# Expert stages: eight and nine weight slots in one cycle in place of six, one of them lent from another buffer

## The edit

The extra slots become five in layer 0 and six in layer 1. In layer 1 one of the six is the first 4096 floats of the second half of `kept`, and five are allocated. The loads of an expert layer take the three ring slots and the extra ones in one cycle of eight or nine, and no longer move the ring's pointer on. The order of the loads, their sizes and the engines' instructions stay as they are.

```diff
+MOST_EXTRA = 6
+
 class Ring:
@@
-        self.extra = None
-        self.arrived = [nc.alloc_semaphore(name=f"weights_arrived_{s}") for s in range(2 * slots)]
-        self.used = [nc.alloc_semaphore(name=f"weights_used_{s}") for s in range(2 * slots)]
+        self.extra = []
+        self.arrived = [nc.alloc_semaphore(name=f"weights_arrived_{s}") for s in range(slots + MOST_EXTRA)]
+        self.used = [nc.alloc_semaphore(name=f"weights_used_{s}") for s in range(slots + MOST_EXTRA)]
...
-    def plan(self, name, source, wide=False, slot=None):
+    def plan(self, name, source, slot=None):
 
         n = len(self.loads)
         if slot is None:
             slot = self.next
             self.next = (slot + 1) % self.slots
-        if wide:
-            if self.wide % (2 * self.slots) >= self.slots:
-                slot += self.slots
-            self.wide += 1
...
     def place(self, slot):
-        return self.buf[:, slot, :] if slot < self.slots else self.extra[:, slot - self.slots, :]
+        return self.buf[:, slot, :] if slot < self.slots else self.extra[slot - self.slots]
@@
-            if (before is not None and before > end) or (slot >= self.slots and self.extra is None):
+            if (before is not None and before > end) or slot - self.slots >= len(self.extra):
                 break
@@
+EXPERT_SLOTS = (5, 6)
@@
     def experts(layer):
         ring.plan(f"router{layer}", by_k(dram["router_w"][layer], 0, NE))
-        for e, part in expert_order():
-            ring.plan(f"moe{layer}_{e}_{part}", expert_load(core, layer, e, part), wide=True)
+        slots = [(ring.next + n) % ring.slots for n in range(ring.slots)]
+        slots += [ring.slots + n for n in range(EXPERT_SLOTS[layer])]
+        for n, (e, part) in enumerate(expert_order()):
+            ring.plan(f"moe{layer}_{e}_{part}", expert_load(core, layer, e, part), slot=slots[n % len(slots)])
@@
-def moe_layer(core, layer, tiles, hT):
+def moe_layer(core, layer, tiles, hT, lent=()):
@@
-        core.ring.extra = core.sb(own, "weight_ring_extra", core.ring.slots, SLOT)
+        more = core.sb(own, "weight_ring_extra", EXPERT_SLOTS[layer] - len(lent), SLOT)
+        core.ring.extra = [more[:, n, :] for n in range(EXPERT_SLOTS[layer] - len(lent))] + list(lent)
@@
-        core.ring.extra = None
+        core.ring.extra = []
@@
-            moe_layer(core, 1, list(range(TC, TT)), kept[:, 0:TX * D].rearrange("p (k n) -> p k n", k=KT))
+            moe_layer(core, 1, list(range(TC, TT)), kept[:, 0:TX * D].rearrange("p (k n) -> p k n", k=KT),
+                      [kept[:, TX * D:TX * D + SLOT]])
```

More of the change, by code:

```diff
@@ L88, in __init__ @@
         self.buf = ctx.enter_context(nc.sbuf_tensor("weight_ring", [P, slots, SLOT], F32))
-        self.extra = None
-        self.arrived = [nc.alloc_semaphore(name=f"weights_arrived_{s}") for s in range(2 * slots)]
-        self.used = [nc.alloc_semaphore(name=f"weights_used_{s}") for s in range(2 * slots)]
+        self.extra = []
+        self.arrived = [nc.alloc_semaphore(name=f"weights_arrived_{s}") for s in range(slots + MOST_EXTRA)]
+        self.used = [nc.alloc_semaphore(name=f"weights_used_{s}") for s in range(slots + MOST_EXTRA)]
         self.loads, self.index, self.issued = [], {}, 0
         self.slot, self.before, self.times, self.turn = [], [], [], []
-        self.last, self.count, self.turns, self.wide, self.next = {}, {}, {}, 0, 0
-    def plan(self, name, source, wide=False, slot=None):
+        self.last, self.count, self.turns, self.next = {}, {}, {}, 0
+    def plan(self, name, source, slot=None):
         n = len(self.loads)
```

## The program it belongs to

```python
def ec_moe(h, w_router, w_gate, w_up, w_down):
    """h (B,n,D). Each expert picks its top-C tokens of each sample's set by softmax affinity."""
    b, n, _ = h.shape
    cap = EC_CAPACITY * n // N_EXPERTS          # 2 * n // 16
    aff = jax.nn.softmax((h @ w_router).astype(F32), axis=-1)
    gate, idx = lax.top_k(jnp.swapaxes(aff, 1, 2), cap)
    bidx = jnp.arange(b)[:, None, None]
    xs = h[bidx, idx]
    hid = jax.nn.silu(jnp.einsum('becd,edf->becf', xs, w_gate)) * jnp.einsum('becd,edf->becf', xs, w_up)
    y = jnp.einsum('becf,efd->becd', hid, w_down) * gate.astype(h.dtype)[..., None]
    return jnp.zeros_like(h).at[bidx, idx].add(y)
```

## Baseline

| | |
|---|---|
| time, median of 3 runs | 4449.97 us (4449.15 to 4458.59) |
| span of the profiled execution | 4453.5 us |
| TensorE busy | 3884.2 us (87%) |
| VectorE busy | 1988.9 us (45%) |
| ScalarE busy | 958.1 us (22%) |
| GpSimd busy | 474.9 us (11%) |
| HBM read / written | 654.94 MB / 23.45 MB |

### Its profile

One profiled execution on the slowest core, in us unless ns is written; L12 is line 12 of the kernel. 1 busy time (PEld: TensorE's weight loads), 2 busy tenths in 40 slices (PEclk: granted clock), 3 DMA queues, 4 the chain that ended last, 5 costly groups with the idle time before them and its releaser, 6 DMA issues. The chain is left out here.

```text
span 4453.5 us, 66004 instructions
## 1 busy us (share of the span) xinstructions
PE 3884.2 (87%) x27752; PEld 2545.9 (57%) x27752; DVE 1988.9 (45%) x3696; ACT 958.1 (22%) x2297; POOL 474.9 (11%) x582
## 2 busy tenths in 40 slices
PE   6988989995999969889899687775978999898998
PEld 3567557773444336565677432222437878457877
DVE  2667557555222213373565511112265445565445
ACT  3434334412000012251432100001132000441000
POOL 0024013100111110240420011110000000000000
PEclk8999999897999989899899799998989999999999
DMA  5510420026999961111212499996201222122221
GB/s 203 188 36 12 151 100 21 2 81 227 383 389 386 391 246 57 62 54 57 75 60 77 179 388 392 393 394 242 91 32 65 95 76 90 57 80 76 84 87 52
DMA packets 250005, 682.65 MB, mean 153 GB/s; under 512 B 17241, under 2 KB 35302, under 8 KB 249710
## 3 DMA queue, kind: packets, MB, share of 16 engines
q1 hardware_dynamic: 235118, 657.46, 39.5%
q0 software_dynamic: 14592, 20.98, 2.3%
HBM read 654.94 MB, written 23.45 MB: 152 GB/s over the span
## 5 line engine op out<-in xcount | busy, mean ns | idle before, releaser
L739 PE MATMUL bank<-hT_b,weight_ring 128*128 128x384 f32 x1792 | 590.4, 489 | 3.1 <-PEq L188 2.5
L739 PEld LDWEIGHTS bank<-hT_b,weight_ring 128*128 128x128 f32 x1792 | 338.1, 191 | 249.5 <-issue 24.9
L2969 PE MATMUL bank<-weight_ring,xs_b 128*32 128x512 f32 x2640 | 319.7, 637 | 64.2 <-DMA weight_ring<-in_moe_w_up 58.0
L2969 PE MATMUL bank<-weight_ring_extra_b,xs_b 128*32 128x512 f32 x2480 | 275.4, 594 | 30.5 <-DMA weight_ring_extra_b<-in_moe_w_up 30.5
L2969 PEld LDWEIGHTS bank<-weight_ring,xs_b 128*32 128x32 f32 x2640 | 84.6, 116 | 274.0 <-issue 186.3
L3026 ACT ACTIVATE moe_silu_b<-bank 128x256 f32<-128x256 f32 x80 | 25.5, 383 | 1001.9 <-PE bank L2969 1001.9
L2189 PE MATMUL bank<-mixed_b,swiglu_sums_b 128*128 128x256 f32 x1056 | 235.2, 379 | 4.3 <-DVE swiglu_sums_b L2236 4.3
L3037 DVE TENSOR_SCALAR xs_b<-bank,factor_b,mod_b 128x64 f32<-128x64 f32 (+1 forms) x384 | 95.5, 325 | 294.9 <-PE bank L2952 294.9
L2189 PEld LDWEIGHTS bank<-mixed_b,swiglu_sums_b 128*128 128x128 f32 x1056 | 200.5, 190 | 32.2 <-issue 5.0
L2938 POOL DMA_INDIRECT residual<-moe_out_b,slot_row_parts x80 | 124.0, 1550 | 728.0 <-DVE moe_out_b L3051 713.4
L2969 PEld LDWEIGHTS bank<-weight_ring_extra_b,xs_b 128*32 128x32 f32 x2480 | 78.5, 110 | 205.7 <-issue 175.2
(11 more groups left out here) (532 smaller groups left out, 6774.9 us busy)
## 6 DMA issues: line engine op xcount, KB each, us to landing
weight_ring_extra_b<-in_moe_w_down SPq DMA_DIRECT2D x34, 2048.0 KB
weight_ring<-in_moe_w_gate SPq DMA_DIRECT2D x66, 1024.0 KB
weight_ring<-in_moe_w_up SPq DMA_DIRECT2D x66, 1024.0 KB
weight_ring_extra_b<-in_moe_w_gate SPq DMA_DIRECT2D x62, 1024.0 KB
weight_ring_extra_b<-in_moe_w_up SPq DMA_DIRECT2D x62, 1024.0 KB
weight_ring<-in_moe_w_down SPq DMA_DIRECT2D x30, 2048.0 KB
weight_ring<-in_ada_w SPq DMA_DIRECT2D x24, 2048.0 KB
weight_ring<-in_ssd_w_in SPq DMA_DIRECT2D x12, 2048.0 KB
```

Of the source, the lines that this page charges most:

```text
L739: last = pe.matmul(acc, w[:, k, c * P:(c + 1) * P], hT[:, k, h * half:(h + 1) * half], start=(k == 0), stop=(k == KT - 1))
L2969: last = pe.matmul(in_bank(g)[lanes[c], :], xs[:, e % 2, kt, g * GROUP:(g + 1) * GROUP], w[:, k, :, c * COLS:(c + 1) * COLS], start=(kt == 0),
```

## Timing with the edit

The kernel now needs 0.52% less time.

The median fell from 4453.70 to 4430.67 us, of four executions each (ratio 0.9948, 95% interval 0.9934 to 0.9963; on 4453.7 us that is 16.5 to 29.4 us less). For the kernel before, the first three executions had given 4449.97 us; the fourth took 4457.43 us. The executions of the changed kernel took 4427.30 to 4436.57 us.

A forecast was written before the change was run, and what follows sets the result against it. The prediction took the bytes to bound layer 1 and TensorE, narrowly, layer 0. Gains of 12 us in layer 1 and 5 us in layer 0 gave 4450 - 17 = 4433 us, between 4421 and 4446 us.

The forecast's parts named there:

- The limits: Expert layers: bytes set layer 1's pace at 392 GB/s; in layer 0 TensorE, busy 153.85 of 160 us, limits narrowly.
- Layer 1: 12 us predicted: Start of layer 1's expert stage: three more slots fill nearly all of 14.3 us, less 2 us, leaving 12 us.
- This step: Layer 1, end of first loads to first freed slot: three windows lack 5.61 MB, or 14.3 us, of DMA transfer.
- The token fetch: Layer 1: the first token fetch, waited on for 5.8 us, then shares the DMA with weights; 2 us off, an estimate.
- The strongest way to the other side: Both layers: token fetch queues behind the extra backlog, 10 and 16 us, time about 4460 us; slower by over 0.2%: 0.05.
- Layer 0: 5 us predicted: Layer 0's expert stage: two more slots return no more than TensorE's weight waits, 3.6 + 3.0 us; taken as 5 us.
- the sum: Both expert layers: 12 us from layer 1 plus 5 us from layer 0, 17 us off 4450 us.
- the next stage's earlier loads: Layer 0: the next stage's first loads come a little earlier, counted as nothing.

## Looking back

### Why the prediction was right in its mechanism and off in its terms

**The main cause.** The change makes the two expert stages shorter because the DMA can load two more slots in layer 0 and three more in layer 1 between the router's selection and the first products, where it stood still before for lack of a free slot. The two expert stages, measured from the first selection to the last down product, fell from 576.7 to 569.3 us and from 545.4 to 534.7 us, 18.1 us together. With all the slots kept but the added first loads held back until the kernel before could have issued them, the stages were back at 575.2 and 547.8 us and the time at 4456.65 us, level with before (ratio 1.0003, interval 0.9986 to 1.0019). More depth by itself gave 1.5 us in layer 0, less than the 1.6 us by which that stage differs between kernels that are alike in it, and nothing in layer 1. With six slots in the changed code, the lent one among them, the stages took 576.7 and 544.9 us, so neither the new code nor the lending gives the gain.

**The limits were named rightly.** The prediction took the bytes as the limit of layer 1 and TensorE, narrowly, as that of layer 0. Layer 1 moves 207 MB before and after, at 391 GB/s in its middle, so only the idle time of the DMA at its start could be won. In layer 0 TensorE is the limit once the DMA is ahead: it was busy for 160.00 of 160 us in the middle after the change, 153.85 before. There the DMA still runs out of free slots: after the change the loads of the head start had landed by 1064.6 us, the next one was issued at 1079.5 us, and no wait for weights came of it.

**Layer 1: 12 us predicted, 10.7, 11.5 and 13.3 us measured** in three executions with six extra slots. The prediction took 14.3 us as the time that the DMA stood still at the start of the stage, and 2 us off for the token fetch. This step held: the rates there, 79 and 176 GB/s in the two worst stretches of 10 us, rose to 355 and 330, and in the stage's first 40 us the DMA moved 4.8 MB more, worth 12.2 us at 392 GB/s. One slot more instead of three gave 3.8 us, a part of one transfer of 2 MiB (5.35 us at that rate).

**The token fetch: 2 us taken off, as an estimate.** It stood for the DMA time that the fetch of the first tokens takes from the weights. In the two stretches with the fetch the DMA engines had a share of 1.03 and 0.98, so they hardly stood still, yet moved 355 and 330 GB/s: 1.0 MB, or 2.5 us, less than at 392. TensorE's own wait for these tokens grew by 3.1 us, from 5.8 to 8.9, but the stage moves the same bytes and the DMA sets its length, so this need not be a second loss; no run tried it by itself. The strongest way to the other side, that the fetch queues behind the whole backlog and costs 16 us in layer 1 and 10 in layer 0, did not come about. In layer 1 the first fetch was issued at 2522.8 us, while weight loads issued before it went on landing until 2540.8 us; it landed at 2529.9 us, ahead of them, 7.1 us after its issue (3.9 us before the change). In layer 0 there was no such backlog: the last of the weights landed at 1064.6 us, 2 us after the fetch was issued, and from the fetch to the first product it took 9.8 us before and 9.9 us after. The Trainium skill, "DMA: Bandwidth & Descriptors", section "Queues, rings and completion order", says that each DMA engine takes turns between the queues that have work, a packet at a time; by that rule a small fetch gets through beside a long run of loads. The fetch that landed 10.9 us ahead of loads issued before it agrees with this.

**Layer 0: 5 us predicted, 7.4 to 9.0 us measured.** This term was too small. The prediction let the stage win back only the 6.6 us for which TensorE was seen waiting for weights, and took off a part of that without a reason. All of it came back: the waits are 6.6 to 7.0 us with three extra slots, 2.4 us with four and none with five (0.3 us in one of three executions), and TensorE's idle time in the stage is 43.0, 38.3 and 36.1 us. Where only layer 0 had more slots, its stage took 567.7 us: TensorE was idle for 36.0 us and busy for 2.0 us less than before, which is no wait for weights.

**What the sum left out, and what was luck.** The time came out at 4430.67 us, close to the 4433 us predicted, and this closeness is in part luck. The two terms missed in opposite directions, 12 us for 10.7 and 5 us for 7.4. The median fell by 23.0 us, 6 more than the 17 predicted, and 3.7 of the 6 come from the kernel before, whose median was 4449.97 us when the prediction was made and 4453.70 us with one execution more.

In the two profiled executions, 25.1 us apart, the stages make up 18.1 us. Layer 0's selection began 7.8 us earlier, the stretch between the two layers was 2.9 us shorter, and the part behind the second layer 3.8 us longer, all in code that the change leaves as it is. The 7.8 us can't be put down to the change: the same changed kernel began its selection at 1034.7 us in one execution and at 1044.0 us in another, and the granted clock in the scan from 700 to 830 us was 0.92 in the kernel before, 1.00 in one execution after and 0.96 in another. Over all kernels with the same code there, the start lay between 1033.1 and 1053.6 us, in no order of the slots. For the stretch between the layers, the prediction counted the next stage's earlier loads as nothing; it took 899.8 to 900.1 us with three extra slots in layer 0 and 894.6 to 898.9 us with four or five, and what does that was not isolated.

Neither series shows clearly that more than the stages came down. The first gives 16.5 to 29.4 us less, which holds their 18.1 us. A second one, with the stages within 0.8 us of the first and 19.3 us below before, gave 27.1 us less by the medians and 19.2 to 43.7 us by its interval. How much of what exceeds the stages is the clock's chance and how much follows from the change stays open.

### What to carry to other kernels

In this kernel extra buffers paid, in the stage that the DMA limits, for the time in which the DMA stood still, not for their depth. To judge such a change elsewhere, look in windows of some 10 us for the hole between the last load that found a free slot and the first slot given back, and count how many transfers fit into it. Where compute is nearly level with the DMA, the same head start can pay only until compute no longer waits; here the first added slot in layer 0 gave 4.8 us and the second 2.6 to 4.2 us, after which no wait for weights was left. A third was not tried. When a gain is a few tenths of a per cent, measure it by the length of the stage in the trace: with one more slot in each layer the totals showed nothing (ratio 1.0002) while the stages were 8.6 us shorter. The rest of the kernel has to be followed beside it: outside the stages those executions were slower, and why was not found.

### What the runs showed of the hardware that was not expected

The time of the same code moved by up to 20.5 us (1033.1 to 1053.6 us to layer 0's first selection), more than the whole change gives in its stages. The granted clock in the scans goes with it. In the three executions that came there by 1034.9 us it was 1.00, the upper of its two levels (2.4 GHz), both from 400 to 500 us and from 700 to 830 us. In the five that came later it was below 1.00 in at least one of the two: 0.92 from 700 to 830 us in two that came at 1042.5 us, 0.88 from 400 to 500 us in the one that came at 1053.6 us. In these scans TensorE is busy for some 90 of 100 us, with short waits between small products, and the clock fell in some executions and not in others. What decided it was not tried.

A fetch of a few rows did not wait here for the loads that were issued before it. While the DMA moved 355 GB/s it landed 7.1 us after its issue, in place of 3.9 us before the change, and ahead of loads that were still landing 18 us after its issue.
